# Order of two engines' work around the first attention units of an encoder layer

## What was changed

In the last query steps and the first units, the order of operations on DVE and ACT is another. On DVE, `highest(1)` to `highest(3)`, `step_norm` and `step_mean` of steps 10 and 11 stand ahead of `step_low` of steps 8 to 10; kb's `weight_lo` stands ahead of `step_norm` of step 9; vb's `weight_lo` stands one unit later. On ACT, `exponent(2)` stands ahead of the unit loop, and the root and high part of step 11 and vb's `weight_hi` one unit later. No operation is added or removed.

```diff
--- before.py
+++ after.py
@@ -655,6 +655,7 @@
                 step_root(s_ - 1)
                 exponent(n)
                 step_high(s_ - 1)
+            exponent(2)
 
             def probs_high(n):
 
@@ -702,15 +703,15 @@
             for n in range(UNITS + 4):
                 if n >= 5 and n % 2 == 1:
                     out_half((n - 5) // 2)
-                if 1 < n < UNITS:
+                if 2 < n < UNITS:
                     exponent(n)
-                if n == 0:
-                    step_root(LAST_Q)
                 if n and n - 1 < UNITS:
                     probs_high(n - 1)
                 if n == 1:
+                    step_root(LAST_Q)
+                if n == 2:
                     step_high(LAST_Q)
-                if n == 2:
+                if n == 3:
                     weight_hi(INDEX["vb", 0])
                 if n == 4:
                     step_square(KB_STEP)
@@ -938,13 +939,18 @@
                     step_low(s_ - 1)
             step_mean(LAST_Q - 2)
             highest(0)
+            weight_lo(INDEX["kb", 0])
             step_norm(LAST_Q - 2)
-            weight_lo(INDEX["kb", 0])
-            step_low(LAST_Q - 3)
             step_mean(LAST_Q - 1)
             highest(1)
+            step_norm(LAST_Q - 1)
+            highest(2)
+            step_low(LAST_Q - 3)
+            step_mean(LAST_Q)
             step_low(LAST_Q - 2)
-            step_norm(LAST_Q - 1)
+            step_norm(LAST_Q)
+            highest(3)
+            step_low(LAST_Q - 1)
 
             def vb_low(t):
 
@@ -995,20 +1001,15 @@
                 dve.tensor_tensor(mixl[:, c, :], mix_of(c), f32(mixh[:, c, :]), ALU.subtract).then_inc(mix_lo, 1)
 
             for n in range(UNITS + 4):
-                if 1 < n < UNITS:
+                if 3 < n < UNITS:
                     highest(n)
-                if n == 0:
-                    step_mean(LAST_Q)
-                    step_norm(LAST_Q)
-                if n == 1:
-                    step_low(LAST_Q - 1)
                 if n >= 5 and n % 2 == 1:
                     out_sum((n - 5) // 2)
                 if n >= 2 and n - 2 < UNITS:
                     probs_low(n - 2)
                 if n == 2:
                     step_low(LAST_Q)
-                if n == 3:
+                if n == 4:
                     weight_lo(INDEX["vb", 0])
                 if n == 6:
                     step_mean(KB_STEP)
```

## What the kernel has to compute

```python
def _layer(x, t5_table, norm1_g, w_in, qn_a_g, kn_a_g, rpb_a, qn_b_g, kn_b_g, sink_b,
           outn_a_g, outn_b_g, w_out, norm2_g, w_gate, w_up, w_down):
    h = _rmsnorm(x, norm1_g)
    proj = h @ w_in
    qa, ka, va, qb, kb, vb = jnp.split(proj, SPLITS, axis=-1)
    qa = _rmsnorm(qa.reshape(B, L, NA_HEADS, HEAD_DIM), qn_a_g)
    ka = _rmsnorm(ka.reshape(B, L, NA_HEADS, HEAD_DIM), kn_a_g)
    ...
    oa = _neighbourhood_attn(qa, ka, va, rpb_a)
    ob = _windowed_gqa(qb, kb, vb, t5_table, sink_b)
    mix = jnp.concatenate([_rmsnorm(oa, outn_a_g), _rmsnorm(ob, outn_b_g)], axis=-1)
    x = x + mix @ w_out
    h = _rmsnorm(x, norm2_g)
    return x + (jax.nn.silu(h @ w_gate) * (h @ w_up)) @ w_down
```

## The kernel as it stood

| | before |
|---|---|
| time, median of 3 | 361.28 us (360.84 to 361.74) |
| the profiled execution: time, span of its slowest core | 360.0 us, 358.2 us |
| PE, PE loads | 94%, 87% |
| DVE, ACT | 72%, 63% |
| chain that ended last | PE 73%, DVE 11%, ACT 10%, issue 3%, DMA 2% |
| DMA | 60.75 MB, 170 GB/s |

### One profiled run, no edit

The page is one execution under the profiler, slowest core; times in us unless marked ns, Lnnn a source line. Parts: engine busy times, 40 slices in busy tenths (PEclk is TensorE's granted clock), DMA queues, the critical chain, the costliest instruction groups (busy, mean ns, idle before and its releaser), DMA issues.

```text
span 358.2 us, 5908 instructions; the slowest of 8 cores (355.3 to 358.2 us)
## 1 busy us (share of the span) xinstructions
PE 337.2 (94%) x2182; PEld 311.9 (87%) x2182; DVE 257.5 (72%) x476; ACT 226.8 (63%) x429; POOL 12.8 (4%) x12
## 2 busy tenths in 40 slices
PE   8799999999699987998999899999999999999995
PEld 6587778888598865877999899999999999999995
DVE  2794468977847766787387798888888888757652
ACT  3982767677648778797368676666666665545430
POOL 3000000000000202201000000000000000000000
PEclk9999999999879996999999999999999999999999
DMA  7984149431324053603745488666667666576600
GB/s 183 315 306 123 59 155 279 156 133 59 123 80 132 1 159 113 189 4 89 265 136 219 132 280 268 207 225 231 202 219 226 212 214 232 185 250 211 179 12 24
DMA packets 21260, 60.75 MB, mean 170 GB/s; under 512 B 2400, under 2 KB 4960, under 8 KB 21232
## 3 DMA queue, kind: packets, MB, share of 16 engines
q1 hardware_dynamic: 21232, 60.38, 53.0%
HBM read 59.52 MB, written 0.85 MB: 169 GB/s over the span
## 4 chain that ended last, share of the span: by engine, by line
PE 73%; DVE 11%; ACT 10%; issue 3%; DMA 2%; SPq 0%; ACTq 0%; DVEq 0%
PE bank L1421 30%; PE bank L1422 14%; PE bank L343 6%; PE bank L345 6%; PE bank L344 6%; DVE w_lo L879 3%; PE bank L1259 3%; ACT w_hi L536 2%; PE bank L1274 2%; DMA x_raw<-x_win 2%; DVE ka L865 1%; PE bank L1330 1%; DVE probs L924 1%; ACT root L575 1%; ACT probs L604 1%
## 5 line engine op out<-in xcount | busy, mean ns | idle before, releaser
L879 DVE TENSOR_TENSOR w_lo<-w_raw,w_hi 128x1024 fp32r<-128x1024 f32 (+1 forms) x88 | 106.9, 1218 | 29.9 <-ACT w_hi L536 29.2
L536 ACT ACTIVATE w_hi<-w_raw 128x1024 fp32r<-128x1024 f32 (+1 forms) x92 | 96.2, 1047 | 22.8 <-PE bank L1422 21.0
L1421 PE MATMUL bank<-x_hl,w_hi 128*128 128x416 f32 x352 | 106.8, 369 | 1.2 <-DVE w_lo L879 1.2
L1422 PE MATMUL bank<-x_hl,w_lo 128*128 128x208 f32 x352 | 91.2, 259 | 0.0
L1421 PEld LDWEIGHTS bank<-x_hl,w_hi 128*128 128x128 f32 x352 | 66.3, 188 | 2.1 <-DVE w_lo L879 1.5
L1422 PEld LDWEIGHTS bank<-x_hl,w_lo 128*128 128x128 f32 x352 | 67.4, 191 | 0.0
L1421 PE MATMUL bank<-hidden_hl,w_hi 128*128 128x416 f32 x176 | 53.3, 368 | 0.0
L1422 PE MATMUL bank<-hidden_hl,w_lo 128*128 128x208 f32 x176 | 45.6, 259 | 0.0
L343 PE MATMUL bank<-xh,w_hi 128*128 128x208 f32 (+3 forms) x128 | 43.3, 338 | 1.6 <-DVE w_lo L879 1.6
L345 PE MATMUL bank<-xh,w_lo 128*128 128x208 f32 (+3 forms) x128 | 40.9, 319 | 0.0
L344 PE MATMUL bank<-xl,w_hi 128*128 128x208 f32 (+3 forms) x128 | 40.7, 318 | 0.0
(11 more groups left out here) (137 smaller groups left out, 538.2 us busy)
## 6 DMA issues: line engine op xcount, KB each, us to landing
w_raw<-panels SPq DMA_DIRECT2D x91, 512.0 KB, 4.6
bias<-table_a SPq DMA_DIRECT2D x16, 208.0 KB
bias<-table_b SPq DMA_DIRECT2D x16, 208.0 KB
x_raw<-x_win SPq DMA_DIRECT2D x7, 408.0 KB, 10.2
x_res<-x_win SPq DMA_DIRECT2D x1, 832.0 KB, 7.2
y_out<-y_sb SPq DMA_DIRECT2D x8, 104.0 KB, 2.8
w_raw<-panels SPq DMA_DIRECT2D x2, 256.0 KB, 3.8
x_raw<-x_win SPq DMA_DIRECT2D x1, 256.0 KB, 4.6
```

Source lines behind the costliest of these rows:

```text
L536: act.activation(hi_lo(p)[0][:, cols], raw(p)[:, cols], ACT.Copy).then_inc(w_hi_done, 1)
L879: dve.tensor_tensor(lo[:, cols], raw(p)[:, cols], f32(hi[:, cols]), ALU.subtract).then_inc(w_lo_dve, 1)
L1421: pe.matmul(out, w[0], hl.rearrange("p a q -> p (a q)"), start=start, stop=False, skip_group_check=True)
L1422: return pe.matmul(out[:, 0:NQ], w[1], hl[:, 0, :], start=False, stop=stop, skip_group_check=True)
```

## A guess before measuring

PE was taken to bound the kernel, except where DVE's order makes it wait. Terms: 3.8 - 0.9 + about 2.1 = 5.0 us, less about 1.0 given back, net 4.0; 361.3 - 4.0 = 357.3 us, between 355.3 and 359.8.

## Timing with the edit

Change in run time: -1.2%.

| | before | after |
|---|---|---|
| time, median of 4 runs each | 361.06 us | 356.56 us (355.66 to 357.98) |
| ratio after / before | | 0.9877, 95% interval 0.984 to 0.9913 |
| span of the slowest core in the profile | 358.2 us | 354.7 us |
| PE, DVE, ACT busy | 94%, 72%, 63% | 95%, 73%, 64% |
| PE's waits between 80 and 106 us | 3.4 + 0.4 us | 2.2 us |

A forecast was written before the change was run, and what follows sets the result against it.

The forecast's parts named there:

- Which waits go: PE's waits before the scores of unit 4 (maximum of unit 2, 3.4 us) and for kb's low panel (0.4 us) go: 3.8 us.
- The new wait: Before the third transpose PE waits some 0.9 us, as postponed low parts hold the turned probabilities' first low part until about 96.5.
- The net of the waits: At the entry to the later units, 3.8 us of removed waits less 0.9 us of new wait.
- The clock: Behind PE's idle stretch, at most 3.3 us of full-speed work was lost to the lowered clock; about 2.1 us comes back.
- The 1.0 us to be given back: In the later units ACT and DVE are nearly full and set part of the pace, so about 1.0 us is lost again.
- The sum: Whole kernel: 5.0 us gained at the entry to the later units, about 1.0 us given back, net 4.0 us.
- The entry term: At the entry to the later units, 3.8 - 0.9 + about 2.1 of clock = 5.0 us gained.
- The way to a slower kernel: Postponed low parts, about 5 us of DVE work, delay transposes and score products, and the clock falls: 362.5 us; slower, chance 0.05.

## Looking back

### Why the prediction came out close

The main cause: in the kernel before, the maximum of unit 2 stood on DVE behind kb's low panel, three low parts and the norm of the last query step, none of which it needs, and PE idled 3.4 us for it; at the end of the idle time or just behind it its granted clock fell to 0.50 on every core. The new order leaves only kb's panel ahead of that maximum, in time in which DVE would have been idle. Both the wait and the fall are gone, and the stretch from the first maximum to that of unit 8 goes from 27.28 to 22.98 us, 4.30 of the 4.5 us gained (the interval of the whole gain is 3.1 to 5.8 us). Filling the idle time with matmuls whose results nobody reads, with DVE and ACT as before, gives 25.74 us without any fall. So the clock is worth 1.54 us and the shorter waits 25.74 - 22.98 = 2.76 us.

- **Which waits go** was right: those for the maximum (3.4 us) and for kb's low panel (0.4 us) are absent after the change. The scores that the maximum needs were put at 92 us; PE had them done at 88.2, what it ran at 91 us were those of unit 3.
- **The new wait** was named rightly, third transpose behind the postponed low parts, and mis-sized: 1.68 us instead of 0.9. PE arrived 10.5 us after the first maximum and not 11.0, and went on after 12.2 and not 11.9. Moving one more low part behind the probabilities cut this wait to 0.26 us, which shows its cause, but shortened the stretch by only 0.45 us.
- **The net of the waits** was foreseen as 3.8 - 0.9 = 2.9 us and measured as 2.76. This is partly luck, as two errors had opposite signs: the new wait was 0.8 us longer, and more went than the 3.8 us. In the kernel with the idle time filled, filling and idle time come to 2.88 + 1.75 = 4.63 us, after the change 2.18 us are idle, 2.45 less. And the scores of unit 3 start 0.22 us behind the small matmuls ahead of them, before 0.55 us, since they no longer wait for the maximum of unit 1: 0.33 us that lie inside PE's busy time and that nobody had counted. Together that is 2.78 us.
- **The clock** was foreseen to give back about 2.1 us; it gave back 1.54 where it had fallen once. The foreseen size was read on core 4, the one core of eight whose clock stayed down for twice as long. There the stretch shortened by 5.36 us in all (28.35 to 22.99), of which about 5.36 - 2.76 = 2.6 us are the clock (an estimate, if the waits brought the same there).
- **The 1.0 us to be given back** in the later units is the step that failed. The units 8 to 16 take 19.95 us before and 19.95 after, units 31 to the feed-forward part 22.88 and 22.87. The reason given, that ACT and DVE are nearly full there, is not so: in units 8 to 16 ACT is busy for 15.8 us of 19.95 and DVE for 13.8, and PE for 18.5. They also start earlier themselves: behind unit 4 their order is the same, and every wait moves along.
- **The sum** was 5.0 - 1.0 = 4.0 us; measured were 4.5. The entry term was 0.7 too high against the 4.30 of the stretch, and the term for giving back 1.0 too high; so the sum came near in part because these two errors took each other back. The other 0.2 us lie inside the interval.
- **The way to a slower kernel** (postponed low parts holding up PE for longer than the waits removed, and the clock falling there too) did not come about: 1.68 us of new waiting, and no fall on eight cores. The danger was real: with the maximum of unit 2 alone moved ahead, the waits fell to 0.7 and 1.3 us close together, and the clock still fell on seven cores of eight; that kernel stood at 0.9945 of the time of before.

The parts are not additive. At full clock the maximum alone brings 25.74 - 24.72 = 1.0 us and kb's low panel alone 25.74 - 24.60 = 1.1 us, but within the whole change the panel's place is worth 0.14 us, since DVE has another gap there that takes it up. ACT's share of the change is worth nothing (22.97 us with its old order).

### What to carry to other kernels

Where an in-order engine feeds TensorE, list what stands ahead of the one result that TensorE waits for, and put behind it whatever is needed later. The Trainium skill, "PSUM — Partial Sum Buffer", section "Engine vs sequencer instructions", calls the queues of ScalarE and VectorE strict FIFO; this trace agrees, the maximum of unit 2 started at 96.13 us, though PE had its scores done at 88.2 and DVE stood idle for 1.36 us in between, for ACT's root. Judge the move by the next thing that TensorE waits for, and add what the clock loses behind the wait. Here a gain made early passed whole through later stages whose order was unchanged (19.95 us before and after).

### What the runs showed of the hardware that was not expected

- **The same wait does not always lower the clock.** With kb's low panel alone moved ahead, eight cores ran one program with PE idle 3.7 to 3.8 us in the stretch; two lost no clock, five lost 1.71 us and one lost 3.41 us. Two waits of 0.67 and 1.33 us, with 0.55 us of transposes between, lowered it to 0.50 (1.2 GHz instead of 2.4) on seven of eight cores; one wait of 1.68 us lowered it on none. So the length of a single wait does not tell it. The Trainium skill, "TensorE: Matmul & The Clock Gate", section "What's actually happening", says that the window in which activity is watched is free-running and is not reset when a kernel starts; the unlike fates of like cores fit this, and no run here shows it.
- **The granted clock has a third level.** The Trainium skill, same page and section, says that K (how many of eight clock pulses pass) is 4 or 8 only. In the stretch from unit 0 to 8 the trace agrees, with 0.50 and 1.00. Elsewhere it does not, and the measurement decides: in the kernel after, cores 2 to 5 ran at 0.81 for a time, here core 5:

```profile
28.00:32.00 4.00, 4.00 (x17) 3.33 (x16) 2.12 (x3) 1.06 (x1) 0.00 (x0) 0.81 0.41 135
```

  Core 5 stayed there from 24.5 to 39.6 us and core 4 about as long, and these two, the slowest of that execution, came to their first maximum at 86.71 and 86.18 us, the other six at 84.3 to 84.8. That the lower clock made them late fits but is not shown by a run; cores 2 and 3 stayed there for 6.6 us only and were not late. The late entry hides about 2 us of the gain: the spans of the slowest cores differ by 3.5 us, though the stretch of the slowest core shortened by 5.4.
- **The loss comes in equal portions.** Every fall seen in this stretch took 1.71 us of full-speed time, or twice that. In elapsed time the first cost 1.54 us (25.74 to 27.28), and the second 1.07 us (27.28 to 28.35) and, with kb's low panel alone moved ahead, 1.27 us (26.15 to 27.42). Much of the difference is where the fall began. On core 4 of the kernel before, the clock was down from 95.9 us on, while PE stood idle until 96.97, so about 0.5 x 1.1 = 0.6 us of the loss fell on no work:

```profile
95.00:96.00 1.00, 0.00 (x0) 0.00 (x0) 0.97 (x4) 0.64 (x2) 0.00 (x0) 0.93 0.02 6
96.00:97.00 1.00, 0.03 (x1) 0.06 (x1) 0.97 (x4) 0.14 (x1) 0.00 (x0) 0.50 0.00 0
```

  On core 0 it fell at 97.2 us, when PE was at work again. Why 1.71 us of lost clock cost only 1.54 there is not shown.
